# Router steps, input queue order, split last loads and gate-first up in a hybrid attention and expert layer

## Chip, cores and metric

The kernel runs on one core of a Trainium2 chip. The metric is device time in microseconds for one execution of the whole layer. All data is float32.

## What is computed

One decoder layer on 256 tokens of width 1024: RMSNorm, an input projection to 1952 columns, two groups of eight attention heads, an output projection with a residual, RMSNorm, and a hierarchical mixture of 32 experts. The last part is where most of the bytes are:

```python
g_sel = argmax(h @ w_rg + b_rg)              # 1 of 4 groups per token
e_top = top2((h @ w_re + b_re)[group g_sel]) # 2 of its 8 experts
weights = softmax_group[g_sel] * softmax(e_vals)
# each expert: w_gate, w_up [1024, 256], w_down [256, 1024]
y = (silu(xb @ w_gate[e]) * (xb @ w_up[e])) @ w_down[e]
out = x + scatter_add(weights * y)
```

## The kernel before, in words

Each engine has a program of its own, written out by hand and ordered by semaphores. Tokens are two blocks of 128 (index t); the model width is eight slices of 128 (index k). B[0] to B[7] are the eight PSUM banks.

**Weights.** An expert has 3 MB: w_gate, w_up, w_down, 1 MB each. All 32 are loaded once, whatever the routing. SP issues nearly every load, in one fixed order (L363 to L465), and all its loads share one queue. Memory holds seven places for w_gate and w_up and six for w_down (`homes`, with a spare set for expert 6). Experts 0 to 7 are loaded ahead of the first up, but for w_down of 7: 7 at L392, 0 and 1 after the early projections (L394), 4 and 5 after the last values product (L407), 2 and 3 in parts around the output projection (L414 to L420), w_up and w_down of expert 6 at L404 and L405 and its w_gate at L425. Expert 8 and all later ones go into a place that a former user has left: `reload_up(e)` waits until that expert's up is done (L429), `reload_down(e)` until its down is done (L434).

**Input stage.** TensorE runs kept-busy matmuls (`keep_busy`, L840, products of ones that nobody reads), transposes x (L849), VectorE copies the transposed blocks out of PSUM times a gain (L1282), and L859 projects, slice by slice of w_in. A matmul of float32 stands in the trace as two records, a transpose as one.

**Router.** After the output projection VectorE adds the residual (L1424), TensorE transposes (L1023), VectorE copies out with a gain (L1282), TensorE forms the logits (`logits`, L1026), VectorE scales them and adds biases (L1439) and then finds the group, the two experts and the 0/1 rows `m01` for both token blocks side by side (L1450 to L1464). TensorE ranks the tokens of each expert with a triangular matrix (L1055 to L1057), VectorE adds the expert's key (L1475) and picks each token's two keys (L1479), compares them with the slots (L1502, L1498), and TensorE gathers the tokens of four experts by a one-hot product (`gather`, L1064). ScalarE normalises the activations for that (`hn`, L744). `start_output` (L1042) puts the residual in the four banks of the output; `keep_busy` fills TensorE's waits.

**Batches.** Four experts make a batch, each with 32 slots. For each expert TensorE runs `up` (L1087, gate and up in one 512-column product, L1114), `fold` (L1118, which adds the four partial sums, after ScalarE copied them, L776), and `down` (L1127) of the expert before. Then `scatter` (L1145) of the batch before, and the gather of the next. The last batch (`batch_last`, L1226) scatters expert by expert in two rounds of four products, since each bank of the output may be written by one quarter at a time:

```python
for r in range(2):
    if r:
        pe_.wait_ge(s["quarter_round"], i + 1)
    for q in range(4):
        t, hf = (q + r + i) % 2, q // 2
```

Its order is: up 28, scatter, fold, up 29, down 28, fold, both rounds of 28, down 29, fill, up 30, both rounds of 29, fold, fill, up 31, fill, fold, down 30, fill, down 31, the rounds of 30 and 31. A fill is `keep_busy`. Then VectorE and ScalarE copy the four banks out and two DMAs store them.

## Time and profile before

| | us |
|---|---|
| median of 3 runs | 346.7 (346.7 to 347.31) |
| profiled execution | 346.06 |
| its span, first to last instruction | 344.4 |
| TensorE busy in the span | 325.2 |
| VectorE, ScalarE, GpSimd busy | 144.1, 108.2, 79.3 |
| DMA moved | 117.41 MB, mean 341 GB/s |

The difference between the profiled execution and its span is launch and end. PE is TensorE's matmuls, PEld its weight loads, DVE VectorE, ACT ScalarE, POOL GpSimd, SPq the queue of SyncE. L numbers are lines of the kernel before. A trailing bracket in a timeline's row is the engine's idle time ahead of it and what ended it. The granted clock is 1.00 at 2.4 GHz and 0.50 at 1.2 GHz; its mean over the span is 0.986.

### The profile page before, as it was taken

Reading aid. Unit: us, or ns where it says so; the run is one execution under the profiler, and the core shown is the slowest. Engines: PE = TensorE matmul, PEld = TensorE weight load, DVE = VectorE, ACT = ScalarE, POOL = GpSimd, SP = SyncE. Lnnn points to the kernel's source line nnn. Section 1 sums busy time; section 2 is a strip of 40 time slices with the busy share of each in tenths; the row PEclk is TensorE's granted clock in tenths of the full one; section 3 lists DMA queues with packets and bytes.
Section 4 is the critical chain, followed back from the end, with each engine's and each line's share of the span. In section 5 each row is a group of like instructions: output and inputs, shape, how many; then the busy total and the mean of one; then the engine's idle time right before and its main releaser. Section 6 shows DMA issues by size and latency. Waiting matters only on the chain.

```text
span 344.4 us, 6179 instructions
## 1 busy us (share of the span) xinstructions
PE 325.2 (94%) x2290; PEld 187.9 (55%) x2290; DVE 144.1 (42%) x430; ACT 108.2 (31%) x289; POOL 79.3 (23%) x141
## 2 busy tenths in 40 slices
PE   8999999998999999999999999999999699868992
PEld 8444445446754547856557456574565265533451
DVE  2000755968843356516533435237361144330511
ACT  4004437367832116243132241322422122220211
POOL 0060856557973100000000000499000000000000
PEclk9999999999999999999999999999999699999998
DMA  7899930019951999769999999999999999999953
GB/s 293 336 391 416 403 166 2 2 20 423 344 207 17 418 427 429 297 270 425 419 421 424 424 396 424 421 420 423 419 421 421 425 420 419 423 421 421 418 238 129
DMA packets 22445, 117.41 MB, mean 341 GB/s; under 512 B 5649, under 2 KB 6161, under 8 KB 10257
## 3 DMA queue, kind: packets, MB, share of 16 engines
q1 hardware_dynamic: 21840, 116.28, 82.9%
q10 hardware_dynamic: 576, 0.74, 0.6%
q8 instruction: 19, 0.31, 0.3%
q14 instruction: 10, 0.07, 0.1%
HBM read 115.97 MB, written 1.05 MB: 340 GB/s over the span
## 4 chain that ended last, share of the span: by engine, by line
PE 72%; DMA 15%; DVE 6%; issue 2%; POOL 2%; ACT 2%; SPq 0%; DVEq 0%; ACTq 0%; POOLq 0%
DMA ring<-in_w_up 15%; PE bank L1114 13%; PE bank L975 8%; PE bank L859 7%; PE bank L1069 7%; PE bank L1124 6%; PE bank L1141 6%; PE bank L1152 5%; PE bank L866 3%; PE bank L840 2%; PE bank L890 2%; PE bank L939 1%; PE bank L1218 1%; PE bank L1030 1%; PE bank L949 1%
## 5 line engine op out<-in xcount | busy, mean ns | idle before, releaser
L1576 DVE COPY zone<-bank 32x256 f32<-32x256 f32 x56 | 23.3, 417 | 57.7 <-PE bank L1141 57.3
L1114 PE MATMUL bank<-ring,x_sb 128*32 128x512 f32 x336 | 42.0, 619 | 5.2 <-DMA ring<-in_w_up 5.1
L1124 PEld LDWEIGHTS bank<-const,zone 128*128 128x128 f32 x256 | 31.6, 191 | 9.7 <-ACT zone L776 4.9
L776 ACT COPY zone<-bank 128x512 f32<-128x512 f32 x28 | 16.4, 586 | 55.9 <-PE bank L1114 54.2
L1124 PE MATMUL bank<-const,zone 128*128 128x32 f32 x256 | 32.9, 272 | 0.1
L1069 PE MATMUL bank<-zone,actT 128*128 128x128 f32 x256 | 32.3, 280 | 0.0
L1069 PEld LDWEIGHTS bank<-zone,actT 128*128 128x128 f32 x256 | 29.7, 192 | 3.7 <-issue 3.3
L975 PE MATMUL bank<-ring,actT 128*128 128x512 f32 x64 | 28.6, 595 | 0.0
L866 PE MATMUL bank<-ring,actT 128*128 128x512 f32 x64 | 28.5, 592 | 0.0
L767 ACT COPY zone<-bank 32x256 f32<-32x256 f32 x56 | 20.5, 365 | 24.6 <-PE bank L1141 24.3
L550 POOL TENSOR_SCALAR zone<-zone,rsum 128x128 f32<-128x128 f32 (+1 forms) x32 | 23.8, 762 | 10.5 <-DVE rsum L1382 10.4
L1152 PE MATMUL bank<-zone 128*128 128x512 f32 x56 | 25.9, 605 | 0.0
L1141 PE MATMUL bank<-ring,zone 128*32 128x256 f32 x368 | 25.1, 392 | 0.6 <-DVE zone L1569 0.6
L859 PE MATMUL bank<-ring,actT 128*128 128x416 f32 (+1 forms) x64 | 25.2, 554 | 0.0
L586 POOL IOTA shared<- 128x224 f32 x1 | 0.8, 803 | 105.5 <-PE bank L1141 105.5
L1114 PEld LDWEIGHTS bank<-ring,x_sb 128*32 128x32 f32 x336 | 9.3, 111 | 20.1 <-issue 12.7
L1141 PEld LDWEIGHTS bank<-ring,zone 128*32 128x32 f32 x368 | 11.5, 113 | 15.9 <-issue 10.5
L785 ACT ACTIVATE zone<-bank 128x64 f32<-128x64 f32 x28 | 6.3, 224 | 42.4 <-PE bank L1124 42.4
L866 PEld LDWEIGHTS bank<-ring,actT 128*128 128x128 f32 x64 | 11.8, 190 | 13.4 <-issue 13.4
L859 PEld LDWEIGHTS bank<-ring,actT 128*128 128x128 f32 x64 | 12.1, 190 | 12.4 <-issue 12.0
L1152 PEld LDWEIGHTS bank<-zone 128*128 128x128 f32 x56 | 10.1, 189 | 15.9 <-issue 10.9
L975 PEld LDWEIGHTS bank<-ring,actT 128*128 128x128 f32 x64 | 11.7, 190 | 12.6 <-issue 12.4
(230 smaller groups left out, 432.9 us busy)
## 6 DMA issues: line engine op xcount, KB each, us to landing
ring<-in_w_down SPq DMA_DIRECT2D x26, 1024.0 KB, 14.5
ring<-in_w_gate SPq DMA_DIRECT2D x25, 1024.0 KB, 15.6
ring<-in_w_up SPq DMA_DIRECT2D x25, 1024.0 KB, 16.8
ring<-in_w_in SPq DMA_DIRECT2D x8, 512.0 KB, 11.8
ring<-in_w_out SPq DMA_DIRECT2D x2, 2048.0 KB, 19.5
ring<-in_w_in SPq DMA_DIRECT2D x8, 464.0 KB, 8.6
extra<-in_w_gate SPq DMA_DIRECT2D x2, 1024.0 KB, 14.6
extra<-in_w_up SPq DMA_DIRECT2D x2, 1024.0 KB, 15.5
```

What stands on the lines that cost most here:

```text
L550: ins = pool.tensor_scalar(ap, ap, rsum[:, t, h:h + 1], None, ALU.mult)
L767: ins = act.copy(y_sb[C * i:C * i + C, 256 * q:256 * q + 256], B[7][C * q:C * q + C, 0:256])
L776: act.copy(u_sb.rearrange("p (g j n) -> p g j n", g=2, j=2), B[5][:, :].rearrange("p (g n j) -> p g j n", g=2, j=2)).then_inc(s["u_ready"], 1)
L859: ins = pe_.matmul(B[4 + 2 * c + t][:, 0:col[c + 1] - col[c]], actT[:, k, t * P:(t + 1) * P], w_in[:, k, col[c]:col[c + 1]], start=(k == 0 ...
L866: ins = pe_.matmul(B[bank][:, :], actT[:, k, t * P:(t + 1) * P], w_in[:, k, col[c]:col[c + 1]], start=(k == 0), stop=(k == KT - 1))
L975: ins = pe_.matmul(B[bank][:, :], actT[:, k, t * P:(t + 1) * P], w_out[:, k, 512 * hf:512 * hf + 512], start=(k == 4 * g), stop=(k == 4 * ...
L1069: ins = pe_.matmul(B[bank][:, k * P:(k + 1) * P], hn[:, t, 4 * part + k, :], hot[:, t, :], start=(t == 0), stop=(t == NT - 1))
L1114: ins = pe_.matmul(B[5][C * j:C * j + C, :].rearrange("p (g n) -> p g n", g=2), x[:, k, C * i:C * i + C], weights[:, k, :, :], start=(k < ...
L1124: ins = pe_.matmul(B[6][:, C * c:C * c + C], u_sb[:, P * c:P * c + P], const[:, CS:CS + C], start=True, stop=True)
L1141: ins = pe_.matmul(B[7][C * q:C * q + C, 0:256], gT[:, j, :], weights[:, j, 256 * q:256 * q + 256], start=(j == 0), stop=(j == 1), skip_gr ...
L1152: ins = pe_.matmul(acc[t][hf][:, :], back[:, t * P:(t + 1) * P], y_sb[:, 512 * hf:512 * hf + 512], start=False, stop=False, skip_group_che ...
L1576: ins = dve.tensor_copy(y_sb[C * i:C * i + C, 256 * q:256 * q + 256], B[7][C * q:C * q + C, 0:256])
```

## The change

- SP queues the x blocks and the first w_in slices in turn. It loads w_up and w_down of expert 3 right after the spare set, expert 5 when all scores are done and expert 4 when all values are, and no longer behind the output projection.
- The input stage has seven kept-busy matmuls instead of nine. Block 0 of x is transposed, projected with slice 0, then block 1 is transposed. VectorE copies the first four transposes out as two pieces.
- The router takes the token blocks one behind the other: block 0's logits and group choice come ahead of or beside block 1's. Logits of block 1 begin with the first half of its transposes. The expert keys are put into the rank's bank by a product with the identity; the picks become four comparisons ahead of the rank, one product and one reduction. Weights and totals come after the one-hot rows. Kept-busy matmuls go from 11 and 6 to 2, 4 and 2.
- The first up of all runs all gate products, then all up products, with a signal after each; w_gate of expert 8 is loaded at the first signal.
- w_gate and w_up of experts 30 and 31 are loaded as halves of 512 KB (slices 0 to 3, then 4 to 7), and their ups wait for the second halves in their middle.
- In the last batch the two rounds of expert 29 stand in the waits for ScalarE's copies of experts 30 and 31; three fills around up 30 and up 31 go or move.

`input_turns(t)` is the loop body of L845 to L851; `scatter_round(i, r)` is round r of `scatter_quarters`.

```diff
 def _(sp):
-for t in range(NT):
-    sp.dma_start(x_sb[:, t, :], a["x"][0, t * P:(t + 1) * P, :]).then_inc(x_in[t], 16)
 w = a["w_in"][0].rearrange("(p k) n -> p k n", k=KT)
 early = C0 + 512
 for k in range(KT):
+    if k < NT:
+        sp.dma_start(x_sb[:, k, :], a["x"][0, k * P:(k + 1) * P, :]).then_inc(x_in[k], 16)
     sp.dma_start(w_in[:, k, 0:early], w[:, k, 0:early]).then_inc(win_in[k], 16)
 ...
-sp.wait_ge(s["pv_done"], 2 * H)
-for x in range(2):
+load_expert(sp, 1, 3, (1,))
+load_down(sp, 1, 3)
+for x, free in ((1, "score_done"), (0, "pv_done")):
+    sp.wait_ge(s[free], 2 * H)
     load_expert(sp, EB + x, EB + x)
     load_down(sp, EB + x, EB + x)
...
 load_expert(sp, 1, 3, (0,))
 sp.wait_ge(s["outp_done"], 8)
 load_expert(sp, 0, 2)
-load_expert(sp, 1, 3, (1,))
-load_down(sp, 1, 3)
...
-reload_up(8)
+sp.wait_ge(s["gate_done"], 1)
+load_expert(sp, up_home(2, 0)[0], 8, (0,))
+sp.wait_ge(s["up_done"], 1)
+load_expert(sp, up_home(2, 0)[0], 8, (1,))
 reload_up(9)
 reload_down(7)
...
     sp.wait_ge(s["up_done"], NE - 2 * EB + i + 1)
-    load_expert(sp, last_homes[i], NE - EB + i)
+    e, half = NE - EB + i, KT * HID // 2
+    for hf, signal in enumerate((gu_in[last_homes[i]], s[f"up_second_{i}"])):
+        for j, w in enumerate((a["w_gate"], a["w_up"])):
+            lo = 2 * j * half + hf * half
+            sp.dma_start(homes[last_homes[i]][:, lo:lo + half],
+                         w[0, e].rearrange("(p h k) n -> p h (k n)", h=2, k=KT // 2)[:, hf, :]).then_inc(signal, 16)
 sp.wait_ge(s["down_done"], NE - EB - 1)
 load_down(sp, last_homes[2], NE - 2)
...
 act.wait_ge(s["logit_done"], 2)
-act.wait_ge(s["lg_ready"], 1)
+act.wait_ge(s["rf_ready"], 2)
 for t in range(NT):
     act.activation(hn[:, t, :, :].rearrange("p k n -> p (k n)"), xn[:, t, :, :].rearrange("p k n -> p (k n)"),
                    ACT.Copy, scale=r_f[:, t:t + 1]).then_inc(s["hn_ready"], 1)
-act.wait_ge(s["r_max"], 1)
+act.wait_ge(s["r_max"], 2)
 for t in range(NT):
     act.activation(gexp[:, t, :], glog[:, t, 0:NG], ACT.Exp, bias=gneg[:, t:t + 1], accum_out=gsum[:, t:t + 1])
-act.wait_ge(s["r_max"], 2)
+act.wait_ge(s["r_max"], 3)
 for t in range(NT):
     ins = act.activation(eexp[:, t:t + 1], top[:, t, 1:2], ACT.Exp, bias=eneg[:, t:t + 1])
...
-keep_busy(9, 7)
+keep_busy(7, 7)
...
-for k in range(KT):
-    pe_.wait_ge(win_in[k], 16)
+ACT_T = (((0, 1), (2, 2), (4, 3)), ((0, 4), (4, 5)))
+def project_early(k, t):
+    if t == 0:
+        pe_.wait_ge(win_in[k], 16)
+    for k0, value in ACT_T[t]:
+        if k == k0:
+            pe_.wait_ge(s["actT_ready"], value)
+    for c in range(2):
+        ins = pe_.matmul(B[4 + 2 * c + t][:, 0:col[c + 1] - col[c]], actT[:, k, t * P:(t + 1) * P],
+                         w_in[:, k, col[c]:col[c + 1]], start=(k == 0), stop=(k == KT - 1))
+        if k == KT - 1:
+            ins.then_inc(s["proj_done"], 1)
+input_turns(0)
+project_early(0, 0)
+input_turns(1)
+project_early(1, 0)
+project_early(0, 1)
+project_early(1, 1)
+for k in range(2, KT):
     for t in range(NT):
-        if k in (0, 4):
-            pe_.wait_ge(s["actT_ready"], 2 * t + k // 4 + 1)
-        for c in range(2):
-            ins = pe_.matmul(B[4 + 2 * c + t][:, 0:col[c + 1] - col[c]], actT[:, k, t * P:(t + 1) * P],
-                             w_in[:, k, col[c]:col[c + 1]], start=(k == 0), stop=(k == KT - 1))
-            if k == KT - 1:
-                ins.then_inc(s["proj_done"], 1)
+        project_early(k, t)
 def project(c, t, bank, k0=0, k1=KT):
...
-    pe_.wait_ge(s["h2T_ready"], 2 * t + 2)
     for k in range(KT):
-        ins = pe_.matmul(B[(7, 4)[t]][:, 0:NG + NE], actT[:, k, t * P:(t + 1) * P], w_r[:, k, :], start=(k == 0), stop=(k == KT - 1))
+        if k % 4 == 0:
+            pe_.wait_ge(s["h2T_ready"], 2 * t + 1 + k // 4)
+        ins = pe_.matmul(B[4 + t][:, 0:NG + NE], actT[:, k, t * P:(t + 1) * P], w_r[:, k, :], start=(k == 0), stop=(k == KT - 1))
     ins.then_inc(s["logit_done"], 1)
...
+keep_busy(2, 7)
+logits(1)
 start_output(0, 1)
-logits(1)
 start_output(0, 0)
 start_output(1, 0)
-keep_busy(11, 5)
 pe_.wait_ge(s["const_in"], 16)
+pe_.wait_ge(s["pool_const"], 1)
+pe_.matmul(B[6][:, 0:NT * NE].rearrange("p (t e) -> p t e", t=NT), ident, e_key.unsqueeze(1).to_broadcast([P, NT, NE]),
+           start=True, stop=False, skip_group_check=True)
+keep_busy(4, 7)
 pe_.wait_ge(s["rank_in"], 1)
-pe_.matmul(B[6][:, 0:NE], tri, m01[:, 0, :], start=True, stop=True)
-pe_.matmul(B[6][:, NE:2 * NE], ones[:, :], m01[:, 0, :], start=True, stop=False)
-pe_.matmul(B[6][:, NE:2 * NE], tri, m01[:, 1, :], start=False, stop=True).then_inc(s["rank_done"], 1)
-pe_.matmul(B[5][:, 0:NE], ones[:, :], m01[:, 0, :], start=True, stop=False)
-pe_.matmul(B[5][:, 0:NE], ones[:, :], m01[:, 1, :], start=False, stop=True).then_inc(s["totals_done"], 1)
+pe_.matmul(B[6][:, 0:NE], tri, m01[:, 0, :], start=False, stop=True, skip_group_check=True)
+pe_.matmul(B[6][:, NE:2 * NE], ones[:, :], m01[:, 0, :], start=False, stop=False, skip_group_check=True)
+pe_.matmul(B[6][:, NE:2 * NE], tri, m01[:, 1, :], start=False, stop=True, skip_group_check=True).then_inc(s["rank_done"], 1)
+for t in range(NT):
+    ins = pe_.matmul(B[7][:, TOT:TOT + NE], ones[:, :], m01[:, t, :], start=(t == 0), stop=(t == 1))
+ins.then_inc(s["totals_done"], 1)
 start_output(1, 1)
-keep_busy(6, 4)
+keep_busy(2, 4)
 def gather(part, bank=None):
...
         pe_.wait_ge(s["u_ready"], EB * b + i)
+    if isinstance(b, int) and b == 0 and i == 0:
+        for g in range(2):
+            for k in range(KT):
+                if g == 0 and k == EB:
+                    pe_.wait_ge(s["xg_ready"], 2)
+                j = k % EB
+                ins = pe_.matmul(B[5][C * j:C * j + C, HID * g:HID * g + HID], xg[:, k, 0:C], weights[:, k, g, :],
+                                 start=(k < EB), stop=(k >= EB), skip_group_check=True)
+            ins.then_inc(s[("gate_done", "up_done")[g]], 1)
...
         j = k % EB
+        if isinstance(b, int) and b == NB - 1 and i >= 2 and k == EB:
+            pe_.wait_ge(s[f"up_second_{i}"], 32)
...
     keep_busy(2, 4)
     up(b, 2)
-    scatter_quarters(1)
+    scatter_round(1, 0)
     fold(n + 2, False)
-    keep_busy(2, 4)
     up(b, 3)
-    keep_busy(2, 4)
+    scatter_round(1, 1)
     fold(n + 3, False)
     down_block(2)
-    keep_busy(1, 4)
+    keep_busy(3, 4)
     down_block(3)
-    scatter_quarters(2)
-    scatter_quarters(3)
+    for i in (2, 3):
+        for r in range(2):
+            scatter_round(i, r)
 batch(0, first=True)
...
+def logits_out(t):
+    dve.wait_ge(s["x1_rt"], t + 1)
+    dve.reciprocal(r_f[:, t:t + 1], ms_f[:, t:t + 1]).then_inc(s["rf_ready"], 1)
+    if t == 0:
+        dve.wait_ge(s["pool_const"], 1)
+        dve.memset(glog[:, :, NG:], NEG)
+    dve.wait_ge(s["rf_ready"], t + 1)
+    dve.wait_ge(s["logit_done"], t + 1)
+    for dst, c0, c1 in ((glog[:, t, 0:NG], 0, NG), (elog[:, t, :], NG, NG + NE)):
+        ins = dve.scalar_tensor_tensor(out=dst, in0=B[4 + t][:, c0:c1], scalar=r_f[:, t:t + 1],
+                                       in1=b_row[:, c0:c1], op0=ALU.mult, op1=ALU.add)
+    step(ins)
...
 dve.wait_ge(s["gx_in"], 16)
-for n in range(4):
+dve.wait_ge(s["xT_done"], 1)
+for k in (0, 2):
+    dve.tensor_tensor(actT[:, k:k + 2, 0:P], B[0][:, k * P:(k + 2) * P].rearrange("p (k n) -> p k n", k=2),
+                      gx[:, k:k + 2].unsqueeze(2).to_broadcast([P, 2, P]), ALU.mult).then_inc(s["actT_ready"], 1)
+for n in range(1, 4):
     turned(n, gx, n, "xT_done", n // 2, 4 * (n % 2), "actT_ready")
...
                                  op0=ALU.mult, op1=ALU.add).then_inc(s["x1_ready"], 1)
+    if t:
+        logits_out(0)
     for hf in range(2):
         turned(2 * t + hf, gf, ((1, 7), (0, 6))[t][hf], "hT_done", t, 4 * hf, "h2T_ready")
-dve.wait_ge(s["x1_rt"], 2)
-step(dve.reciprocal(r_f, ms_f))
...
+def group_choice(t):
+    step(dve.max(top[:, t, :], glog[:, t, :]))
+    step(dve.max_index(top_i[:, t, :], top[:, t, :], glog[:, t, :]))
+    dve.tensor_scalar(gneg[:, t:t + 1], top[:, t, 0:1], -1.0, None, ALU.mult).then_inc(s["r_max"], 1)
+    step(dve.tensor_copy(gnum[:, t:t + 1], top_i[:, t, 0:1]))
+    step(dve.tensor_scalar(masked[:, t, :], g_num.rearrange("p g e -> p (g e)"), gnum[:, t:t + 1], NEG,
+                           ALU.not_equal, ALU.mult))
+    step(dve.tensor_tensor(masked[:, t, :], masked[:, t, :], elog[:, t, :], ALU.add))
+group_choice(0)
+logits_out(1)
+group_choice(1)
 def both(make):
     make(0)
     step(make(1))
-both(lambda t: dve.max(top[:, t, :], glog[:, t, :]))
-both(lambda t: dve.max_index(top_i[:, t, :], top[:, t, :], glog[:, t, :]))
-dve.tensor_scalar(gneg, top[:, :, 0], -1.0, None, ALU.mult).then_inc(s["r_max"], 1)
-step(dve.tensor_copy(gnum, top_i[:, :, 0]))
...
                                    op0=ALU.is_equal, op1=ALU.add)
 ins.then_inc(s["rank_in"], 1)
+for n in range(2):
+    for t in range(NT):
+        ins = dve.tensor_scalar(picked[:, 2 * n + t, :], e_num, enum[:, t, n:n + 1], None, ALU.is_equal)
+step(ins)
+dve.wait_ge(s["rank_done"], 1)
+spread = picked.rearrange("p (n t) e -> p n (t e)", n=2)
+step(dve.tensor_tensor(spread, spread, B[6][:, 0:NT * NE].unsqueeze(1).to_broadcast([P, 2, NT * NE]), ALU.mult))
+dve.tensor_reduce(key_w[:, 0:2, :].rearrange("p n t -> p (n t)"), picked, AX.X, ALU.add).then_inc(s["key_ready"], 1)
+dve.wait_ge(s["key_ready"], 1)
...
+both(lambda t: dve.tensor_scalar(hot[:, t, :], slot_row, key_w[:, 0, t:t + 1], None, ALU.is_equal))
+one_hot_add(slot_row, key_w)
+dve.wait_ge(s["totals_done"], 1)
+dve.tensor_copy(totals, B[7][:, TOT:TOT + NE])
 dve.wait_ge(s["r_exp"], 1)
 step(dve.tensor_scalar(wden, eexp, 1.0, None, ALU.add))
 step(dve.tensor_tensor(wden, wden, gsum, ALU.mult))
 step(dve.reciprocal(key_w[:, 2, :], wden))
 dve.tensor_tensor(key_w[:, 3, :], key_w[:, 2, :], eexp, ALU.mult).then_inc(s["weight_ready"], 1)
-dve.wait_ge(s["rank_done"], 1)
-step(dve.tensor_tensor(keys, B[6][:, 0:NT * NE].rearrange("p (t e) -> p t e", t=NT),
-                       e_key.unsqueeze(1).to_broadcast([P, NT, NE]), ALU.add))
-for n in range(2):
-    for t in range(NT):
-        ins = dve.scalar_tensor_tensor(out=picked[:, 2 * n + t, :], in0=e_num, scalar=enum[:, t, n:n + 1], in1=keys[:, t, :],
-                                       op0=ALU.is_equal, op1=ALU.mult, accum_out=key_w[:, n, t:t + 1])
-ins.then_inc(s["key_ready"], 1)
...
-both(lambda t: dve.tensor_scalar(hot[:, t, :], slot_row, key_w[:, 0, t:t + 1], None, ALU.is_equal))
-dve.wait_ge(s["totals_done"], 1)
-dve.tensor_copy(totals, B[5][:, 0:NE])
-one_hot_add(slot_row, key_w)
```

## Rows read from the trace of the kernel before

**Rows 1.** Windows by stage: busy time of each engine, granted clock, DMA share, GB/s

```profile
100.00:110.00 10.00, 10.00 (x46) 5.01 (x44) 3.75 (x11) 2.72 (x10) 4.40 (x6) 1.00 0.00 1
...
142.00:147.00 5.00, 5.00 (x48) 4.13 (x51) 1.43 (x3) 0.00 (x0) 0.00 (x0) 1.00 0.65 213
...
154.00:200.00 46.00, 46.00 (x439) 27.02 (x442) 20.77 (x61) 13.06 (x35) 0.00 (x0) 1.00 1.01 423
```

**Rows 2.** Chain of work that ended last, last batch: start us, us, what

```profile
268.46 25.85 DMA ring<-in_w_up
...
326.07 0.69 PE bank L1218 x8
...
328.53 0.53 PE bank L840 x4
329.10 1.97 PE bank L1114 x16
```

**Rows 3.** Timeline of TensorE, ups of experts 23 and 30, each row's idle time last

```profile
271.58 3.64 PE L1114 MATMUL bank<-ring,x_sb 128*32 128x512 f32 x16 [3.19 <-DMA ring<-in_w_up]
...
324.15 0.16 PEld L1114 LDWEIGHTS bank<-ring,zone 128*32 128x32 f32 x8 [0.76 <-DMA ring<-in_w_up]
```

**Rows 4.** DMA issue of L318 at 200.62 us, time to landing

```profile
DMA to landing us min/median/max: 5.2/5.2/5.2
```

**Rows 5.** DMA issue of L318 at 147.92 us, time to landing

```profile
DMA to landing us min/median/max: 4.8/4.8/4.8
```

**Rows 6.** Timeline of TensorE and of its weight loads, input stage

```profile
1.06 4.21 PE L840 MATMUL bank<-ones 128*128 128x128 f32 x18 [1.06 <-DVE ones L1277]
5.06 2.94 PE L849 MATMUL bank<-const,x_sb 128*128 128x128 f32 x16
7.97 25.17 PE L859 MATMUL bank<-ring,actT 128*128 128x416 f32 x64
...
7.97 0.19 PEld L859 LDWEIGHTS bank<-ring,actT 128*128 128x128 f32 x1 [0.15 <-DMA ring<-in_w_in]
```

**Rows 7.** DMA issues of identity and gx on ScalarE's queue: KB, us to landing

```profile
const<-in_consts ACTq DMA_DIRECT2D x1, 64.0 KB, 3.7
...
gx<-in_attn_norm_g ACTq DMA_DIRECT2D x1, 4.0 KB, 4.9
```

**Rows 8.** Timeline of VectorE, router to first gathered halves

```profile
131.44 1.29 DVE L1282 TENSOR_TENSOR actT<-bank,gf 128x512 f32<-128x512 f32 x2 [1.04 <-PE bank L1023]
...
134.80 0.38 DVE L1439 SCALAR_TENSOR_TENSOR tables<-bank,st,b_row 128x4 f32<-128x4 f32 x2 [1.50 <-PE bank L1030]
...
136.84 0.29 DVE L1458 MAX8 tables<-tables 128x8 f32<-128x32 f32 x2
...
139.75 0.23 DVE L1475 TENSOR_TENSOR tables<-bank,mk 128x64 f32<-128x64 f32 x1 [0.34 <-PE bank L1057]
...
141.44 0.61 DVE L1498 SCALAR_TENSOR_TENSOR zone<-tables,key_w,zone 128x128 f32<-128x128 f32 x2
...
146.04 0.69 DVE L1510 TENSOR_TENSOR x_sb<-bank,gf 128x512 f32<-128x512 f32 x1 [1.09 <-PE bank L1069]
```

**Rows 9.** Timeline of TensorE, router

```profile
134.59 1.96 PE L1044 MATMUL bank<-xn,const 128*128 128x512 f32 x4
136.39 2.62 PE L840 MATMUL bank<-ones 128*128 128x128 f32 x22
...
140.93 1.50 PE L840 MATMUL bank<-ones 128*128 128x128 f32 x12
```

**Rows 10.** DMA issues of L465, last w_down in two halves, min/median/max to landing

```profile
DMA to landing us min/median/max: 23.8/24.3/24.8
```

**Rows 11.** DMA issue of L318 at 304.17 us, w_up of expert 31, time to landing

```profile
DMA to landing us min/median/max: 24.9/24.9/24.9
```

**Rows 12.** Windows around stops of TensorE (PE busy first, PEclk before the DMA share)

```profile
272.00:276.00 4.00, 4.00 (x28) 1.13 (x24) 0.00 (x0) 0.59 (x1) 0.00 (x0) 0.50 1.01 422
...
307.00:311.00 4.00, 2.01 (x24) 0.42 (x16) 2.21 (x6) 0.73 (x2) 0.00 (x0) 1.00 1.01 422
```

More of the change, by code:

```diff
@@ L47 @@
 SLOT = 3 * KT * HID
+TOT = 384
 KEY = S
@@ L1192, in down_block @@
             def down_block(i):
-                n, weights = NE - EB + i, down_w[down_home(NB - 1, i)[0]]
+                n, home = NE - EB + i, down_home(NB - 1, i)
                 pe_.wait_ge(s["g_ready"], n + 1)
-                pe_.wait_ge(dn_in[down_home(NB - 1, i)[0]], 16 * down_home(NB - 1, i)[1])
+                pe_.wait_ge(dn_in[home[0]], 16 * home[1])
                 pe_.wait_ge(s["y_dve"], n)
@@ L1203, in down_block, with scatter_round @@
                         ins = pe_.matmul(B[7][C * q:C * q + C, 0:256], (gT_last if i == EB - 1 else gT)[:, j, :],
[L1204 removed]
+                                         down_w[home[0]][:, j, 256 * q:256 * q + 256], start=(j == 0), stop=(j == 1), skip_group_check=True)
                 ins.then_inc(s["down_done"], 1)
[L1207 removed]
+            def scatter_round(i, r):
                 n = NE - EB + i
[L1210 to L1224 removed]
+                if r == 0:
+                    pe_.wait_ge(s["y_dve"], n + 1)
+                    pe_.wait_ge(s["y_act"], n + 1)
+                    pe_.wait_ge(s["quarter_ready"], 1)
+                else:
+                    pe_.wait_ge(s["quarter_round"], i + 1)
+                for q in range(4):
+                    t, hf = (q + r + i) % 2, q // 2
+                    ins = pe_.matmul(acc[t][hf][:, 256 * (q % 2):256 * (q % 2) + 256],
+                                     back_quarter[C * q:C * q + C, i, t * P:(t + 1) * P], y_quarter[C * q:C * q + C, i, :],
+                                     start=False, stop=False, skip_group_check=True)
+                if r == 0:
+                    ins.then_inc(s["quarter_round"], 1)
+                elif i == EB - 1:
+                    ins.then_inc(s["scat_done"], 4)
             def batch_last():
@@ L1235, in batch_last @@
                 fold(n + 1, False)
-                scatter_quarters(0)
+                for r in range(2):
+                    scatter_round(0, r)
                 down_block(1)
@@ L1447, in both @@
                 step(make(1))
[L1450 to L1457 removed]
+            dve.wait_ge(s["r_max"], 2)
             both(lambda t: dve.max(top[:, t, :], masked[:, t, :]))
```

46 lines of the change are left out of this document (10 added, 36 removed).

## The prediction

> **What bounds the kernel now.** I read the page first. It shows TensorE busy nearly throughout, but kept-busy matmuls and modelled ends are in that, so it does not tell what sets the end. The windows by stage do: the DMA engines move 1 GB/s from 100 to 110 us, 213 from 142 to 147, and from the first reload on, 423 [rows 1]. The chain of work that ended last confirms it: it goes through the landing of a w_up in the last reloads, 25.85 us from the issue, and then through the last batch [rows 2]. In TensorE's timeline the ups of the last experts wait for w_up: 3.19 us at 271.58, 0.76 at 324.15 [rows 3]; before 268 us none does. So the end is the start of the stream of expert weights, plus its bytes, plus the last batch. Three things count: what happens up to the first reload, whether the stream runs dry on its way, and the tail.
>
> One more row matters. The issue at 200.62 us (w_gate of expert 15, which waits for the up of expert 10) landed 5.2 us later [rows 4]; the issue at 147.92, into an empty queue, landed after 4.8 [rows 5]. The queue was 0.4 us from empty at 200.62. Whatever the stream gains beyond TensorE's own gain is cut to 0.4 us there.
>
> **The change part by part**, in microseconds taken from the end.
>
> SP, attention stage: w_up and w_down of expert 3, and expert 5 (now on score_done), leave earlier and fill the idle 100 to 110 us [rows 1]. The waits they pass on SP are met by then. But all bytes that were asked for had landed before the first reload anyway, and the engines stood idle ahead of it; that reload waits for a matmul, not for a byte. The idle time from 142 to 149 is the cover: value 0, and with no cover 10 us of earlier stream would be at stake. Expert 4 goes behind expert 5 and still lands over 40 us ahead of its up: 0.
>
> Input stage: the queue is now x block 0, w_in 0, x block 1, w_in 1. Before, nine kept-busy matmuls (18 records) ran from 1.06 us, 16 transposes from 5.06, and the first projection at 7.97, held by w_in 0, third in the queue [rows 6]. Now seven (14 records, 0.22 us apart) end near 4.2; identity lands at 0.71 + 3.7 = 4.4; eight transposes at 0.22 end near 6.15. The gain gx lands only at 1.15 + 4.9 = 6.05 [rows 7], so VectorE's first half block is done near 6.5 and the first four projection records start at 6.6. The low clock of the start ended near 7.2: only some 9.5 transposes at 0.22 and the rest at 0.11 give the 16 in 2.94. With that clock again, the four records end at 8.4. X block 1, third now, is in time. Eight transposes take 0.9, then 60 records of 0.393 (25.17 / 64) 23.6: the end is at 32.9, for 7.97 + 25.17 = 33.15 before. Value 0.3; at best 0.5 (all of it at the full clock), at worst -1.4 (rival 1). The attention stage, a chain of engines, moves with it.
>
> Router: logits(1) started after both transposed halves (131.44 + 1.29); now after the first, near 132.1: 0.65 earlier. VectorE has to fit logits_out(0) in ahead of those halves: logits(0) ends near 130.95, its two operations take 0.38, so it is free at 131.4 and the halves start as before. group_choice(0), 1.2 us, lies beside logits(1). Behind logits(1) come 0.4 for the two operations and 1.2 for one token block, where both took 1.6 (135.2 to 136.84) [rows 8]. The common choice starts at 135.75: 1.1 earlier, so rank_in comes near 137.65. TensorE reaches the rank matmuls at 137.65 too: from 133.9 three start_outputs of 0.9, the e_key product of 0.1, and four kept-busy matmuls, 8 x 0.11 [rows 9]. Then VectorE had 2.3 us from 139.75 to hot_ready at 141.44 + 0.61: an addition, four picks with accumulation, four hot operations, the totals copy. The comparisons now lie beside the rank; a product and a reduction of 128 elements remain. The trace has neither; the nearest rows bound each: 0.23 (64 elements, L1475) and 0.31 (128, L1498), and I take 0.3. With two steps and the hot pairs that is 1.75: hot_ready at 140.3. The cover of kept-busy matmuls behind start_output shrinks from six to two and ends at 140.2; before, it ended at 142.4 and held the gather up by 0.3. The gather starts near 140.35: 2.05 earlier. The work put behind it (weights, totals copy, 0.9 on VectorE) ends at 141.3, ahead of the first gathered half. On ScalarE hn now needs the two reciprocals, the second at 134.1, and ends at 136.3: no part of the path.
>
> First up: 32 records of 256 columns for 16 of 512, the same columns, 0. But gate's fifth step comes 0.47 us into it and wants the second gathered half, ready at 146.04 + 0.69 of the old frame; the joint product came there after 0.93. So the up ends 0.3 later. The gate reload of expert 8 leaves at 147.3 of that frame instead of 147.92: 0.6 for the stream. TensorE is then 0.3 + 2.05 - 0.3 = 2.05 ahead, the stream 2.95, and the issue for expert 15 cuts that to 2.05 + 0.4 = 2.45.
>
> Tail: four loads of 1 MB become eight of 512 KB. The halves of the last w_down, one queued behind the other, landed 1.2 us apart (308.01 + 24.8 and 310.18 + 23.8) [rows 10], no more than 512 KB take at 421 GB/s: value 0 for their size. The Trainium skill, page DMA: Bandwidth & Descriptors, section Bandwidth, asks for transfers of at least 1 MiB; with the fixed 2.0 us of its section on the anatomy of one DMA, an estimate by that page adds 8 us for four more. In the old frame up 30 starts 0.76 earlier, at 323.4, and ends at 325.3. The first scatter round (0.69) goes in the copy that follows, where both rounds stood ahead of fold 30, and the fill of 0.53 is gone: fold from 326.05, up 31 at 327.05 instead of 329.10. Expert 31's last half lands at 304.17 + 24.9 = 329.05 [rows 11], the first two halves 2.5 earlier, so the second part of up 31 runs from 329.1 to 330.1, for 331.05 before. Its second round goes in the next copy, and the rest keeps its length; down 31 meets its last half (334.0) with under 0.1 to spare. Value 0.95; at worst 0, at best 2.0 (329.10 to 327.05).
>
> Sum: 2.45 + 0.95 = 3.4. The profiled execution took 346.06 us, so 342.7 in its terms; the median of the runs, 346.7, stands 0.64 above it, and the forecast is 343.3.
>
> **The rivals.** (1) The clock rises late at the start. TensorE now stops twice ahead of 7 us, 0.2 for identity and 0.4 for gx, with less filled in. A record took 0.22 us there and 0.11 later [rows 6, 9], and behind the stop of 3.19 us the granted clock was 0.50 from 272 to 276, 1.2 GHz for 2.4 [rows 12]. If four of TensorE's early microseconds run low that ran high, up to 2 are lost; with 1.7, 345.0. The Trainium skill (TensorE: Matmul & The Clock Gate, Part 1) has the low clock as the default that activity releases. (2) The router gives half: the smaller pieces each end in a wait on VectorE's own semaphore. 1.0 is lost: 344.3. Against it, such waits cost 0.03 between rows. (3) The stream does not follow: another issue runs dry, or an engine lags. Only the tail is left, or less: 345.8 to 346.7. (4) Slower: up 31 now stops for 1 us in its middle, with two fills gone around it. If the clock halves there, the 6.8 us of TensorE's work up to the end (half an up, fold, two downs, scatters) double: 346.7 - 3.4 + 6.8 = 350.1; it decides from 3.4 us of that work at the low clock. Against it: with TensorE busy for 2.01 of 4 us from 307 to 311, the clock stayed at 1.00 [rows 12]. (5) Transfers of 512 KB pay alone: 4.8 from issue to landing for 2.5 in the stream, 4 x 2.3: 352.5, but rows 10 speak against it. (6) Better: the queue has more slack at expert 15, or the early clock is full: 342.6.
>
> **How the numbers follow.** Forecast 0.56, rival 1 0.15, rival 2 0.12, rival 3 0.07, rival 4 0.03, rival 5 0.01, rival 6 0.06. The low end is rival 6 with 0.6 of the tail's bound (342.0); the high end takes in rivals 1 and 2 and a slightly larger loss of clock (345.3). Outside lie rivals 3, 4, 5 and edges, under 0.2. A measurement can tell about 0.2%, 0.7 us, from no change: the forecast and rivals 1, 2 and 6 are faster, 0.89; rival 3 the same, 0.07; rivals 4 and 5 slower, 0.04.
>
> **What would show it.** First projection near 6.6 us and its early group ending 0.3 before 33.15; rank matmuls some 1.5 and gather 2.3 earlier; the gate reload of expert 8 near 145.0; the gate of expert 15 landing 4.8 after its issue; up 31 in two pieces with a DMA wait between, and from its end the same time to the end as now. A stream at the old times, idle DMA engines between 150 and 330, or a clock of 0.5 behind 320 us would make the forecast wrong.

## The result and the profile after

The changed kernel takes **345.41 us** (median of 11 runs, 344.45 to 346.44) beside 347.19 of the kernel before on the same chip (346.52 to 349.11). The ratio is 0.9946, 95% interval 0.9928 to 0.9964: 1.9 us faster, where the prediction had 3.4 (343.3 us, range 342.0 to 345.3). Run again beside other kernels it gave 0.9967 (0.9941 to 0.9993), 1.15 us. The direction was right, the size about twice too large, and the median 0.1 us outside the range. Medians here and below are of all executions; the ratios leave out four that ran in a slower state (349.4 to 351.5 us, one each of e3, e4, e6 and the kernel before). The profiled execution took 345.25 us, its span 343.4; before it was 346.06 and 344.4.

TensorE, input stage (start us, us, line, what), for [rows 6]:

```profile
1.06 3.35 PE L850 MATMUL bank<-ones 128*128 128x128 f32 x14 [1.06 <-DVE ones L1323]
4.46 1.16 PE L861 MATMUL bank<-const,x_sb 128*128 128x128 f32 x8
6.24 1.79 PE L876 MATMUL bank<-ring,actT 128*128 128x416 f32 x4 [0.62 <-DVE actT L1352]
7.87 1.05 PE L861 MATMUL bank<-const,x_sb 128*128 128x128 f32 x8
```

VectorE, router, for [rows 8]: the second block's logits, common choice, comparisons beside the rank, product, reduction, hot pairs.

```profile
134.28 0.38 DVE L1341 SCALAR_TENSOR_TENSOR tables<-bank,st,b_row 128x4 f32<-128x4 f32 x2 [0.24 <-PE bank L1058]
...
135.93 0.29 DVE L1517 MAX8 tables<-tables 128x8 f32<-128x32 f32 x2
...
137.74 0.67 DVE L1529 TENSOR_SCALAR tables<-mk,tables 128x32 f32<-128x32 f32 x4
138.84 0.29 DVE L1533 TENSOR_TENSOR tables<-tables,bank 128x128 f32<-128x128 f32 x1 [0.43 <-PE bank L1089]
139.16 0.29 DVE L1534 TENSOR_REDUCE key_w<-tables 128x4 f32<-128x128 f32 x1
...
140.00 0.61 DVE L1551 SCALAR_TENSOR_TENSOR zone<-tables,key_w,zone 128x128 f32<-128x128 f32 x2
```

TensorE, gather, first up and second up:

```profile
140.68 3.84 PE L1102 MATMUL bank<-zone,actT 128*128 128x128 f32 x32
144.44 0.64 PE L1138 MATMUL bank<-ring,x_sb 128*32 128x256 f32 x8
145.29 1.50 PE L1138 MATMUL bank<-ring,x_sb 128*32 128x256 f32 x24 [0.21 <-DVE x_sb L1568]
...
148.63 1.92 PE L1159 MATMUL bank<-ring,x_sb 128*32 128x512 f32 x16
```

The common choice starts 0.9 earlier than in [rows 8], the gather at 140.68 for 142.27, the first up at 144.44 for 145.94. Then the split up meets its data: its fifth step waits for the second gathered half, and the up takes 2.29 us for 1.85. The second up is only 1.06 ahead of before (148.63 for 149.69), and TensorE keeps that lead exactly: the issue for expert 15 comes at 199.55 for 200.62. Its time to landing, for the 5.2 of [rows 4]:

```profile
DMA to landing us min/median/max: 5.9/5.9/5.9
```

So 1.07 at the issue became 0.37 at this landing. One engine lags there: the first of the 16 DMA engines was done with it 1.31 us earlier than before, the eighth 1.06, the fifteenth 1.47, and the next w_down is again 0.95 ahead (210.73 for 211.68). In the tail (TensorE's timeline, then the chain), for [rows 2]:

```profile
323.15 1.92 PE L1159 MATMUL bank<-ring,zone 128*32 128x512 f32 x16
325.00 0.71 PE L1263 MATMUL bank<-zone 32*128 32x256 f32 x8
325.77 1.08 PE L1169 MATMUL bank<-const,zone 128*128 128x32 f32 x8
326.78 1.07 PE L1159 MATMUL bank<-ring,zone 128*32 128x512 f32 x8
329.04 1.06 PE L1159 MATMUL bank<-ring,zone 128*32 128x512 f32 x8 [1.19 <-DMA ring<-in_w_up]
```

```profile
311.99 17.01 DMA ring<-in_w_up
329.00 0.04 issue
329.04 1.11 PE bank L1159 x8
```

The tail does what was forecast, fold for fold: 9.8 us from the last landing to the store's first issue, 10.6 before. But that last landing is at 329.00, where it was at 304.17 + 24.9 = 329.05 [rows 11]. **In this pair the stream's whole lead is gone at its end**, and the gain is the tail's. The runs of the parts, below, say otherwise of the median: there most of it is the router's.

### The profile page after: what moved, and what is told of

The parts are those of the page before. It is cut to its first block, busy times and chain, and to the rows that moved or that the text cites. A ratio compares the mean times of both kernels' runs of the same rounds, so it can differ in the third digit from the quotient of the medians.

```text
span 343.4 us, 6173 instructions
## 1 busy us (share of the span) xinstructions
PE 323.0 (94%) x2282; PEld 184.7 (54%) x2282; DVE 146.6 (43%) x432; ACT 108.3 (32%) x289; POOL 78.6 (23%) x141
## 3 DMA queue, kind: packets, MB, share of 16 engines
HBM read 115.97 MB, written 1.05 MB: 341 GB/s over the span
## 4 chain that ended last, share of the span: by engine, by line
PE 64%; DMA 20%; DVE 6%; SPq 3%; POOL 2%; issue 2%; ACT 2%; DVEq 0%; ACTq 0%; POOLq 0%
DMA ring<-in_w_up 18%; PE bank L1159 12%; PE bank L1002 8%; PE bank L876 7%; PE bank L1102 6%; PE bank L1169 5%; PE bank L1186 5%; PE bank L1197 4%; PE bank L893 3%; SPq L469 3%; PE bank L917 2%; DMA gx<-in_attn_norm_g 1%; PE bank L966 1%; PE bank L1058 1%; PE bank L976 1%
## 5 line engine op out<-in xcount | busy, mean ns | idle before, releaser
L1159 PE MATMUL bank<-ring,x_sb 128*32 128x512 f32 x320 | 40.8, 629 | 5.5 <-DMA ring<-in_w_up 5.5
```

What stands on the lines that cost most here:

```text
L1159: ins = pe_.matmul(B[5][C * j:C * j + C, :].rearrange("p (g n) -> p g n", g=2), x[:, k, C * i:C * i + C], weights[:, k, :, :], start=(k < ...
```

## Experiments

Each kernel ran in 6 to 12 executions beside the kernel before; e12 in one. Ratios are to the kernel before on the same chip.

**e1, the router part alone.**

```diff
-            both(lambda t: dve.max(top[:, t, :], glog[:, t, :]))
...
+            group_choice(0)
+            logits_out(1)
+            group_choice(1)
```

> The kernel before with the router part of the change alone (input stage, SP attention loads, joint first up, whole last loads and tail order as before). Theory: the router's gather starts about 1.6 us earlier (1.65 was seen with everything in), the first up is joint and costs nothing more, TensorE and the reload of expert 8 are both some 1.6 us earlier, and the stream of expert weights carries this to the end, less what the slowest DMA engine loses: 1.0 to 1.6 us faster than before. Rival, the stream does not follow: the reloads leave 1.6 us earlier but the last w_up lands as before, and the time is within 0.3 us of before. Rival, the profiled pair understates it: 2.0 us.

Measured: 345.44, ratio 0.9964 (0.9945 to 0.9983), 1.25 us. The gather starts at 140.76, and with the joint up behind it TensorE is **1.41** ahead at expert 15 (199.21): more than the whole change has. The last w_up landed at 327.84, 1.2 earlier. In this profile the stream does follow, and the router part alone has two thirds of what the whole change gains.

**e2, the input stage alone.**

```diff
+                if k < NT:
+                    sp.dma_start(x_sb[:, k, :], a["x"][0, k * P:(k + 1) * P, :]).then_inc(x_in[k], 16)
```

> The input stage alone (queue order of x and w_in, half turns, projection split). Theory: the late projection group starts about 0.6 us earlier, and the attention stage keeps or loses that according to three small VectorE operations near 88 us, which took 0.3 to 0.6 us each beside GpSimd work in the profile after and 0.17 before. If that loss belongs to the shifted meeting of VectorE and GpSimd, TensorE stands only 0.0 to 0.1 ahead at the router and the time is within 0.2 us of before. Rival, the loss came from the earlier weight loads of the attention stage: then the 0.6 us reach the router and the time is 0.4 to 0.6 us below before.

Measured: 346.43, 0.9993 (0.9969 to 1.0017). Nothing that can be told from 0; the gather at 142.31.

**e3, halves and tail order alone.**

```diff
+                for hf, signal in enumerate((gu_in[last_homes[i]], s[f"up_second_{i}"])):
...
-                keep_busy(2, 4)
                 up(b, 3)
+                scatter_round(1, 1)
```

> The 4-step halves for experts 30 and 31 with the tail order, nothing ahead of it changed. Theory: the tail's gain is separate from the stream's: 0.9 us faster than before (0.8 to 1.0). Rival, eight transfers of 512 KB cost something: less than 0.5. Rival, the stream did not follow at all and everything measured is the tail: then this gives the whole of the change's gain, 1.8 us.

Measured: 346.12, 0.9992 (0.9964 to 1.0019): less than the 0.9 us of the theory. The profile shows two possible reasons. The four loads of experts 30 and 31, now eight, took 10.27 us from the landing ahead of them (319.18 to 329.45), where four took 9.92 (319.13 to 329.05), at 410 GB/s for 424. And the granted clock was 0.55 and 0.59 from 308 to 316 us, behind TensorE's waits for w_up, so that TensorE began up 31 at 328.99, where the change's profile has 326.78, and had only 0.46 us of it done when its last half landed (329.45).

**e4, first up joint for its first four steps, then gate, then up**, otherwise the change.

```diff
+                    for k in range(EB):
+                        pe_.matmul(B[5][C * k:C * k + C, :].rearrange("p (g n) -> p g n", g=2), xg[:, k, 0:C],
+                                   weights[:, k, :, :], start=True, stop=False, skip_group_check=True)
+                    pe_.wait_ge(s["xg_ready"], 2)
...
-                        for k in range(KT):
+                        for k in range(EB, KT):
```

> The change, but in the first up the four steps before the second gathered half are joint (512 columns), then the gate's last four, then the up's last four; the gate's signal is at the same place. Theory: the split's wait falls (TensorE reached the gate's fifth step 0.7 us before its data, and the first up took 2.29 us for 1.85): TensorE is 0.3 to 0.45 us further ahead, the gate reload as before it, and the time is 0.2 to 0.45 us below the changed kernel's. Rival, the stream is set by the slowest DMA engine and not by TensorE's lead at expert 15: no difference, within 0.15 us.

TensorE, the same stretch as above:

```profile
144.21 1.06 PE L1134 MATMUL bank<-ring,x_sb 128*32 128x512 f32 x8
145.09 1.05 PE L1140 MATMUL bank<-ring,x_sb 128*32 128x256 f32 x16
```

The up takes 1.86 us again; TensorE is 1.72 ahead at expert 15, 0.28 of it from the attention stage (below). Time: 345.19, 0.9952 (0.9931 to 0.9972), 1.65 us: level with the change, so the 0.2 to 0.45 us expected of it are not shown. The profiled execution met the mechanism of rival 4. Windows, then the chain:

```profile
324.00:328.00 4.00, 3.13 (x28) 1.44 (x24) 2.24 (x10) 0.81 (x2) 0.00 (x0) 1.00 1.01 411
328.00:332.00 4.00, 3.44 (x19) 1.13 (x20) 0.00 (x0) 0.59 (x1) 0.00 (x0) 0.57 0.76 306
```

```profile
328.56 1.93 PE bank L1161 x8
330.49 1.17 PE bank L1265 x8
331.66 1.08 PE bank L1171 x8
```

The granted clock falls to 0.57 (1.2 GHz for most of the window) while TensorE waits in the middle of up 31, and eight matmuls take 1.93 us for 1.11, a scatter round 1.17 for 0.69: 1.3 us, not the 6.8 of the rival, since the clock is back at 331.7.

**e5, whole last loads.**

```diff
-                for hf, signal in enumerate((gu_in[last_homes[i]], s[f"up_second_{i}"])):
...
+                load_expert(sp, last_homes[i], NE - EB + i)
```

> The change with the last two w_gate and w_up pairs as four whole loads of 1 MB; the tail's order stays new. In the profile of the halves alone, the eight loads of expert 30 and 31 took 10.27 us from the last landing ahead of them (319.18 to 329.45) where the four took 9.92 before (319.13 to 329.05). Theory: half loads, whose pieces are 4 KB a partition and not 8, cost the stream 0.35 us, and give back 0.86 (1.11 us of up 31 behind its last landing for 1.97): whole loads make the change some 0.5 us slower, and the last w_up lands 0.35 earlier. Rival, no such cost: the stream's end is the same and the time 0.85 us slower. Rival, the stream is not what ends the tail in most executions: no difference.

Measured: 347.23, 1.0007 (0.9976 to 1.0038), against 345.93 for e8 beside it. The four whole loads took 9.94 us from the landing ahead of them (318.65 to 328.59), so the half loads' price is there, 0.3. The 1.3 us between the medians are more than either account gives, and the intervals overlap. Sorted by their mean granted clock, the executions tell where they lie: the five of each at 0.983 or above have medians of 345.72 here and 345.83 in e8, the seven of each below it 347.47 and 346.27. So the halves earned nothing that shows where the clock was high, and 1.2 us where it was low; that is a sorting after the fact, of few executions.

**e6, joint first up, gate reload behind it as before.**

```diff
-            sp.wait_ge(s["gate_done"], 1)
-            load_expert(sp, up_home(2, 0)[0], 8, (0,))
...
+            reload_up(8)
```

> The change with the joint first up and the gate reload of expert 8 behind it, as before. Theory: TensorE's lead at the issue for expert 15 rises from 1.06 us to 1.5 to 1.7, and the gate reload of expert 8 leaves about 0.2 us later than in the change (146.2 for 146.0), since the up no longer starts and stops; the split's gain for the stream is lost behind expert 15 anyway. The time is the change's or up to 0.4 us less. Rival, the stream keeps its whole lead from the first reload: the time is 0.2 us above the change's.

Measured: 345.2, 0.9931 (0.9906 to 0.9955), 2.4 us, and 0.7 below e8 beside it; their intervals overlap. The gate-first up with its early reload earns nothing here. The profiled execution was a poor one (lead 1.01 at expert 15, last w_up 329.85) and does not explain the median.

**e7, fills in the last batch**, otherwise the change.

```diff
+                if isinstance(b, int) and b == NB - 1 and i in (0, 1):
+                    keep_busy((2, 6)[i], 4)
...
+                    if isinstance(b, int) and b == NB - 1 and i == 3 and k == EB:
+                        keep_busy(4, 4)
```

> The change with kept-busy matmuls ahead of three waits for weights in the last batch (two in front of up 28, six in front of up 29, four in the middle of up 31). In the profile of the joint variant the granted clock was 0.57 from 328 to 332 us, and the eight matmuls behind the pause in up 31 took 1.93 us for 1.11; in the profile of the halves alone it was 0.55 from 308 to 312, and up 31 came 0.7 us late. Theory: such low spells fall into the tail in about half of the executions and cost the median some 0.3 to 0.5 us; with the pauses filled no low clock shows behind 306 us, and the time is 0.3 to 0.5 us under the change's. Rival, the spells are not tied to the pauses, or the fills themselves come late: no difference or up to 0.3 us slower.

Measured: 345.4, 0.9962 (0.9935 to 0.9989), 0.5 below e8 beside it, which the intervals don't tell from 0. What they did to the clock is clear. Draw a line at a mean granted clock of 0.983. Below it were 26 of 102 executions of the kernel before and 13 of 23 of the change; of 54 executions of the six kernels with such fills (e7, e9 to e11, e13, e14), **none**.

**e8, the changed kernel once more.**

> The changed kernel once more, beside the other three on the same chip, for a second profile. Theory: the ratio to the kernel before is again 0.9946 within 0.002; TensorE is again 1.1 us ahead at the issue for expert 15, while the landing of the last w_up differs from the first profile's 329.00 by up to 1.4 us, because it follows the slowest of the 16 DMA engines, and one instruction fetch sets one engine back by about that much. Rival, the landing is the same within 0.1 us: then the lag belongs to the kernel and not to the execution.

Measured: 345.93, 0.9967 (0.9941 to 0.9993), a little further from 0.9946 than the 0.002 expected. TensorE 0.93 ahead at expert 15. The last landing, from the chain:

```profile
329.70 1.11 PE bank L1159 x8
```

329.65, where the first profile had 329.00 and e7, the same up to 306 us, had 327.88. The DMA records say why. A load is landed when the slowest of 16 engines has done its share, and the engines don't catch up while the queue is full. In e8 the half loads of w_up land at 320.56, 323.12 and 325.69, 2.57 us apart, but the last one is 3.96 behind (329.65), by its slowest engine alone: the eighth engine was done at 327.83, the fifteenth at 328.38. At 325.4 us there is one 16 KB packet on the instruction queue, which section 3 of the page lists beside the kernel's own:

```profile
q1 hardware_dynamic: 22416, 116.28, 83.5%
q10 hardware_dynamic: 576, 0.74, 0.6%
q8 instruction: 19, 0.31, 0.4%
```

Some such fetches of code are followed by a landing up to 1.4 us late (309.3 us in the profile after, where 307.63 is followed by 311.49), others by none. My reading is that it counts when the fetch meets the engine that is already last. At the last w_up the slowest engine ends 1.5 to 3.9 us behind the first (2.3 before, 2.7 after, 1.5 in e7, 3.9 in e12). All this is read from the coincidence: the records name no engine, no kernel here moved a fetch, and the late landing at 205.44 in the profile after has no fetch between 194 and 208 us.

**e9, e10, e11: both repairs (e4 and e7 together), then the same with the old input stage, and with the old SP loads of the attention stage.**

```diff
-            for x, free in ((1, "score_done"), (0, "pv_done")):
-                sp.wait_ge(s[free], 2 * H)
+            sp.wait_ge(s["pv_done"], 2 * H)
+            for x in range(2):
```

> The change with both repairs: the first up joint for its first four steps (0.65 us more lead for TensorE) and the pauses of the last batch filled. Theory: both gains add, some 0.4 and 0.5 us; 344.5 us or 2.2 to 2.8 below the kernel before, and no low clock behind 280 us. Rival, the slowest DMA engine takes the lead back: no better than with the fills alone, 1.6 below before.

> As the variant with both repairs, with the input stage of the kernel before. Theory: the input stage is worth nothing. In two kernels with the old input stage the first projection started at 7.46 to 7.49 us and the late group at 32.48 to 32.50; in four with the new one the late group started at 32.46 to 32.55; the profile on which the prediction rested, with 7.97 and 32.98, was the one that stood apart. Time within 0.3 us of the variant with both repairs, late group at 32.5. Rival, the new stage gains its 0.3 to 0.5 in the median: slower by that.

> As the variant with both repairs, with the SP loads of the attention stage as before. Theory: worth 0, all bytes have landed before the first reload; within 0.3 us. Rival, the earlier loads cost or save something at the first reload: its landing or that of the following ones differs by more than 0.3 us.

Measured: 345.25, 0.9961 (0.9947 to 0.9976); 344.98, 0.9958 (0.9946 to 0.9971); 345.6, 0.9971 (0.9957 to 0.9985). The old input stage is 0.3 us below e9 and the old SP loads 0.35 above it, both well inside the intervals: neither part is shown to be worth anything. The repairs did not add. In e9's chain no DMA stands from 318 us on; it is TensorE with the copies of other engines between, and its fill in up 31 ended 0.2 us behind the landing (328.62 for 328.41).

**e12, the kernel before once more.**

> The kernel before, profiled once more. Theory: the input stage's 7.97 us for the first projection was that execution's own; now 7.5, and the late group at 32.5 for 32.98. Two VectorE operations of two elements near 88 to 90 us then take 0.48 and 0.57 for 0.18 and 0.17, and the score stage stands within 0.1 us of the first profile from 91 us on. Rival, the old input stage is bound to 7.97 by its own order: the same value again.

Measured: one execution, 348.17 us. TensorE's timeline:

```profile
5.06 2.08 PE L849 MATMUL bank<-const,x_sb 128*128 128x128 f32 x16
7.50 25.17 PE L859 MATMUL bank<-ring,actT 128*128 128x416 f32 x64 [0.37 <-DMA ring<-in_w_in]
32.51 1.88 PE L866 MATMUL bank<-ring,actT 128*128 128x512 f32 x4
```

The first projection at 7.50 and the late group at 32.51, for 7.97 and 32.98 in the profile that the prediction used: that one's w_in 0 landed at 7.92, here by 7.5. The second half of the expectation failed. VectorE, the two small operations near 89 us, first in the first profile of before, then in the profile after:

```profile
89.15 0.18 DVE L1368 TENSOR_SCALAR mk<-mk 128x2 f32<-128x2 f32 x1
89.95 0.17 DVE L1368 TENSOR_SCALAR mk<-mk 128x2 f32<-128x2 f32 x1
```

```profile
88.44 0.48 DVE L1432 TENSOR_SCALAR mk<-mk 128x2 f32<-128x2 f32 x1
89.49 0.57 DVE L1432 TENSOR_SCALAR mk<-mk 128x2 f32<-128x2 f32 x1
```

In e12 they took 0.19 and 0.17, and the score stage stayed 0.56 ahead up to the first reload (147.36 for 147.92). They are short in before, e4 and e12 and long in all the others, e13 with the same code up to there among them: it goes by execution, not by kernel. The kernel before has thus no single position: e12 issues for expert 15 at 200.05, only 0.50 behind the change, and e13 at 200.61. This execution also ran at a low clock late (windows):

```profile
308.00:312.00 4.00, 2.00 (x20) 0.44 (x16) 2.22 (x6) 0.73 (x2) 0.00 (x0) 0.65 1.01 420
312.00:316.00 4.00, 4.00 (x15) 1.30 (x8) 0.00 (x0) 0.59 (x1) 0.00 (x0) 0.50 1.03 426
```

Its last w_up landed at 330.08, and up 31 started at 331.04, late by TensorE's own work.

**e13, the kernel before with fills; e14, e9 with two fill steps for four in up 31.**

```diff
+                if isinstance(b, int) and b == NB - 1 and i in (0, 1):
+                    keep_busy((2, 6)[i], 4)
```

> The kernel before with kept-busy matmuls ahead of up 28 (two) and up 29 (six), nothing else. Theory: low spells of the clock behind 306 us belong to the pauses of the last two batches in both kernels; no execution has a mean clock under 0.9825, and as 21 of 85 executions of the kernel before had one, the median falls by 0.1 to 0.3 us only. Rival, the kernel before loses as much by them as the change: the median falls by 0.5 us or more, and the change's shortfall is not the clock's.

> The variant with both repairs, with two kept-busy steps (0.55 us) for four (1.09) in the middle of up 31. Theory: there the fill ended 0.2 us behind the landing of the last half, so TensorE set the end; now the landing sets it, and the end comes 0 to 0.3 us earlier; 345.0 for 345.25, or the ratio 0.996 within 0.001. Rival, the shorter fill lets the clock fall in the tail: executions with a mean clock under 0.9825 come back, and the median is above the longer fill's.

Measured: e13 346.39, 0.9978 (0.9965 to 0.9991), 0.8 us from the ratio and 1.0 between the medians. Of the rival, this holds: fills gain at least as much here as in the change (0.2 by the ratios of e7 and e8, 0.5 by their medians), so the change's shortfall is not the clock's. That low spells are what they save here is not shown: a quarter of the executions of the kernel before are below 0.983 and 0.64 to 0.84 us longer, which makes 0.2 us of the 0.8. The interval reaches down to 0.3; where the rest comes from stays open. e14: 344.62, 0.9934 (0.9909 to 0.9959), 2.3 us, the fastest ratio but one (e6) and below the change's in both of its measurements, with overlapping intervals; by the ratios 1.5 us below e13, which has fills too. The 0.996 within 0.001 that was expected missed it. No execution has a mean clock under 0.983, so that rival did not come. Its up 31 meets the data almost without a pause:

```profile
327.31 0.64 PE bank L850 x4
327.95 0.01 issue
327.97 1.11 PE bank L1165 x8
```

## Why the prediction was right in direction and wrong in size

The table has the terms of the sum; leads are against [rows 4] and the landing of w_up 31.

| step | predicted | measured in the change |
|---|---|---|
| input stage, at the projections' end | 0.3 | 0.0 (e2, e10; 0.58 in the profile pair, mostly before's late w_in 0) |
| router, at the gather | 2.05 | 1.6 (142.27 to 140.68) |
| first up, for TensorE | -0.3 | -0.44 |
| TensorE at the issue for expert 15 | 2.05 | 1.07, 0.93, 1.0 (after, e8, e7) |
| stream | 2.45 | 1.2 to 1.6 at w_up 28; -0.6 to 1.2 at w_up 31 |
| tail behind the last landing | 0.95 | 0.82 in the profile, and -0.3 for the half loads ahead of it |

**The first failed step is TensorE's lead at the issue for expert 15**: 2.05 for 1.0. The router's part was too large by 0.45. The new operations came as priced (product 0.29, reduction 0.29, the gather ready 0.1 behind hot_ready). Of the 0.45, 0.13 is in the sum itself, which counts from 142.4, where the gather before started at 142.27. Another 0.18 lies ahead of the common choice, which started 0.9 earlier and not 1.1: logits(1) started at 132.20 for the 132.1 of the sum, and its products and the steps of one block behind them took 0.1 longer. The last 0.13 lies between the choice and hot_ready, where VectorE waits 0.43 for the rank. Rival 2 put such a loss on waits between the pieces; the rows show the 0.03 there that spoke against it. The input stage's 0.3 was no gain at all. I had seen the 7.97 of [rows 6] and explained it by the queue's order; it was one late landing. Where w_in 0 lands at 7.45, TensorE's early work leaves only 0.24 to 0.37 us idle ahead of it (e1, e12), and the new order only moves the second eight transposes behind the first projections (9.14 + 23.5 in e2, 7.49 + 25.2 in e1: the same end). And the first up costs 0.44, as e4 shows by taking it back, and the gather ahead of it 0.1 (3.84 for 3.74). That the pair of profiles gives a fair 1.07 is luck: the kernel before was 0.58 behind at the late group, by that landing, and had made it up at the router (129.06 for 129.01), because its two small VectorE operations near 89 us took 0.35 us for 1.05.

**The second failed step is that the stream would keep, down to its last landing, what it has behind expert 15.** The cut there, to 0.4 us behind TensorE's lead, is no failure. Windows, before first, then after:

```profile
200.00:204.00 4.00, 4.00 (x48) 1.98 (x44) 1.05 (x3) 1.54 (x4) 0.00 (x0) 1.00 0.96 365
```

```profile
196.00:200.00 4.00, 4.00 (x52) 2.04 (x44) 1.05 (x3) 1.81 (x5) 0.00 (x0) 1.00 0.93 393
200.00:204.00 4.00, 4.00 (x48) 1.91 (x40) 1.05 (x3) 1.68 (x5) 0.00 (x0) 1.00 0.89 330
```

The windows beside them move 420 to 426 GB/s, so both queues ran dry for some engines, after's for longer. The stream's lead of 1.62, by the slowest engine at the w_down ahead (201.70 for 203.32), became 1.03 to 1.47 for fifteen engines, TensorE's 1.07 and up to 0.4 above it. But "the queue was 0.4 us from empty" treated it as one server. It is 16, and before its slowest was not near empty: 203.32 and the 2.49 us of a megabyte give 205.81, this landing. An earlier issue could not have moved that engine. The first reload's 1.9 us (145.99 for 147.92) reached expert 28 as 1.57 in this pair (307.63 for 309.20), 1.2 and 1.4 in e8 and e7, which is TensorE's 0.9 to 1.1 and the 0.4 within 0.15 us. The loss that the forecast left out comes behind it: in the profile after the next landing is 3.86 us away, where 2.49 is the rule, and the half loads cost 0.3, so 0.05 is left at w_up 31; e7 keeps 1.2. The prediction named this as rival 3, "an engine lags", and gave it 0.07 of the chance and the whole stream as its price: it takes all of it in two of three profiles of the change and little in the third.

**The tail came as forecast in the profile, and one term ahead of it was set too low.** The runs do not confirm the tail's size: halves and tail alone gave 0.3 us (e3), and taking the halves out of the change cost 1.3 (e5), neither clear of noise. Transfers of 512 KB cost nothing by [rows 10]; the eight here cost 0.3 us in all, by e3 and e5, and the runs do not say why they differ from the halves of w_down. The estimate from the Trainium skill was 8 us for them, by the 2.0 us of the page DMA: Bandwidth & Descriptors, section Anatomy of one DMA, which is a figure for transfers that GpSimd issues; for SyncE's loads in a full queue the traces show a twenty-fifth of it.

**Rival 1 did not come**: the first eight transposes took 1.16 us in the profile after and 1.97 in e8 and e2, so the rise of the clock varies, but the late group began at 32.40, 32.55 and 32.49. **Rival 4** exists: it fell once in these profiles (e4) and cost 1.3 us there. The medians of executions with a low mean clock were 0.35 and 0.44 us above those of the others for the change, 0.64, 0.78 and 0.84 for the kernel before, and 0.47 to 1.75 in e1 to e6. The change has such executions more often (13 of 23 for 26 of 102), and on these few numbers loses less in each. That the two balance is worked out, not shown by one run; e13 says only that fills are worth as much without the change.

Sum of what was measured, by w_up 31's landings: median 329.00 of three profiles of the change (e7 counted), 329.22 of four with the old queue: 0.2; with the tail 0.8, 1.0 us, where the runs gave 1.2 to 1.9. Three and four profiles are too few for the difference of landings that vary by 1.8 us. By the runs of the parts the shares are the other way round: 1.25 for the router (e1), 0.2 for the input stage (e2) and 0.3 for halves and tail (e3), 1.8 in all, of which only the first is clear of noise. What stays open is why single engines fall back, and how the rest divides between them and the clock; and why the two VectorE operations are long or short.

## What to carry to other kernels

A saturated queue ends with its slowest engine: read a stream's lead at the landings and not at the issues, and don't expect it to survive to the end undiminished. A gain worked out from one late row of one profile (7.97 us) may be that execution's; a second profile of the same kernel costs less than an argument on it. Before a product is split so that half of it signals early, price the data that its second steps wait for: here joint steps up to that wait, and the split behind it, gave the early signal for nothing (gate reload at 146.03 in e9, 145.99 in the change).

## What the hardware showed unexpectedly

- The granted clock falls to 0.50 behind pauses (270.52 to 273.93, 301.24 to 304.65 in the profile after, behind waits of 3.06 and 1.87 us), and not behind each pause: the 1.19 us in up 31 brought no low clock in the first profile after, and one in e4. With kept-busy matmuls ahead of two or three waits six profiles have none between 308 and 336 us, where seven of the ten without them do, and no execution of 54 has a mean under 0.983.
- Two VectorE operations on 128x2 elements take 0.18 and 0.17 us in some executions and 0.48 and 0.57 in others, of the same code (before and e12 short, e13 long; the change long, e4, which differs from it only behind 144 us, short). GpSimd runs the same operations beside them either way, and no record shows what they meet.
- Landings of the same megabyte in the same kernel lie 0.65 us apart between two executions (329.00 and 329.65), from a stream that was 0.36 apart at w_up 28 (307.63 and 307.99).
